# Hybrid GLA and RWKV-7 block with experts: head mean folded into the turn of V, squares read from PSUM, another order of the filler tiles

### What is the reference?

```python
prev = jnp.pad(z_rwkv, ((0, 0), (1, 0), (0, 0)))[:, :-1]
u = z_rwkv + mu * (prev - z_rwkv)                       # the token shift
r, k, v, xw, xa, xg = _split(u, ...)
w_log = -jax.nn.softplus(-(w0 + jnp.tanh(xw) @ w2)) - 0.5
a = jax.nn.sigmoid(a0 + xa @ a2)
g = jax.nn.sigmoid(xg) @ g2
kk = (k * k_k).reshape(hs)
kk = kk / jnp.maximum(jnp.sqrt(jnp.sum(kk * kk, axis=-1, keepdims=True)), 1e-12)
kmod = k * (1.0 + (a - 1.0) * k_a)

def step(state, inp):                                   # state: heads x 64 (of v) x 64 (of k)
    r_t, w_t, k_t, v_t, a_t, b_t = inp
    sa = jnp.einsum('bhij,bhj->bhi', state, a_t)
    state = state * w_t[:, :, None, :] + sa[..., None] * b_t[:, :, None, :] + v_t[..., None] * k_t[:, :, None, :]
    return state, jnp.einsum('bhij,bhj->bhi', state, r_t)

y = rwkv7_scan(rf, decay, kmod, vf, -kk, kk * a)
mean = jnp.mean(y, axis=-1, keepdims=True)              # over the 64 channels of a head
var = jnp.mean(jnp.square(y - mean), axis=-1, keepdims=True)
y = ((y - mean) * lax.rsqrt(var + RWKV_GN_EPS)).reshape(Bn, S, RWKV_WIDTH) * ln_w + ln_b
y = y + (jnp.sum(rf * kmod * r_k, axis=-1, keepdims=True) * vf).reshape(Bn, S, RWKV_WIDTH)
return y * g
```

### What was edited?

V is no longer turned by a transpose but by a product with `centre`, the identity minus 1/64 within each head, so that `y` comes out without its head mean; the mean product and the two VectorE instructions on it are gone, and ScalarE squares `y` from PSUM ahead of its copy. The low-rank products `lw` and `la` are issued in turns. Each GpSimd split is four instructions of a quarter block, and whoever waits for a block still waits for all of it. VectorE runs `shift` of the next round before update 2 in place of after state 2, and `SHARE` puts the tiles that it needs ahead of that point.

```diff
--- before.py
+++ after.py
@@ -55,12 +55,12 @@
 
 
 
-POINTS = ("prep", "pt", "s0", "u1", "s1", "u2", "s2", "u3", "y", "mean", "var")
+POINTS = ("prep", "pt", "s0", "u1", "s1", "u2", "s2", "u3", "y", "var")
 SHARE = (
-    (2, 1, 1, 1, 1, 1, 1, 2, 0, 1, 1),
-    (3, 1, 1, 1, 1, 1, 1, 1, 0, 1, 1),
-    (2, 1, 1, 1, 1, 1, 1, 2, 0, 1, 1),
-    (4, 1, 1, 1, 1, 1, 1, 1, 1, 1, 3),
+    (2, 4, 1, 0, 1, 0, 1, 1, 1, 1),
+    (3, 3, 1, 0, 1, 0, 1, 1, 1, 1),
+    (2, 4, 1, 0, 1, 0, 1, 1, 1, 1),
+    (4, 1, 1, 1, 1, 1, 1, 1, 2, 3),
 )
 VECTOR_SPLITS = (("rk", 0), ("rv", 0))
 
@@ -158,8 +158,6 @@
         if it + 1 < ITERS:
             order.append(("bo", it + 1))
         more("y")
-        order.append(("mean", it))
-        more("mean")
         order.append(("var", it))
         more("var")
     for m in range(KD):
@@ -256,6 +254,7 @@
         below = sb("below", [P, CH])
         upto = sb("upto", [P, CH])
         eye = sb("eye", [P, CH])
+        centre = sb("centre", [P, P])
         upto8 = sb("upto8", [P, P], U8)
         low8 = sb("low8", [P, len(LEVELS), CH], U8)
         up8 = sb("up8", [P, len(LEVELS), CH], U8)
@@ -452,7 +451,7 @@
             if blocks[n] in VECTOR_SPLITS:
                 eng.wait_ge(w_lo_by_vector, VECTOR_SPLITS.index(blocks[n]) + 1)
             else:
-                eng.wait_ge(w_lo_ready, sum(b not in VECTOR_SPLITS for b in blocks[:n + 1]))
+                eng.wait_ge(w_lo_ready, KD // 2 * sum(b not in VECTOR_SPLITS for b in blocks[:n + 1]))
 
         def join(eng, half):
 
@@ -664,7 +663,9 @@
                 n = block_index[(kind, it)]
                 pool.wait_ge(w_hi_ready, n + 1)
                 hi, lo, slot = w_parts(n)
-                pool.tensor_tensor(lo, slot, hi.bitcast(F32), ALU.subtract).then_inc(w_lo_ready, 1)
+                for k in range(0, KD, 2):
+                    pool.tensor_tensor(lo[:, k:k + 2, :], slot[:, k:k + 2, :], hi[:, k:k + 2, :].bitcast(F32),
+                                       ALU.subtract).then_inc(w_lo_ready, 1)
 
             for kind in ("lora", "lr") + ROUND:
                 split_lo(kind, 0)
@@ -876,12 +877,12 @@
                 for h in range(2):
                     name = ("y", it, h)
                     await_filled(act, name)
+                    act.activation(ysd[:, :, CH * h:CH * h + CH], view(name, 4, CH), ACT.Square).then_inc(ysq_ready, 1)
                     drains(act.activation(ys4[:, :, CH * h:CH * h + CH], view(name, 4, CH), ACT.Copy), name)
                 if it + 1 < ITERS:
                     decays(it + 1)
                     bonus_sums(it + 1)
                 more("y")
-                more("mean")
                 await_filled(act, ("var", it))
                 drains(act.activation(y_std, view(("var", it), 512), ACT.Sqrt, bias=epsc[:, 2:3], scale=1.0 / HN), ("var", it))
                 more("var")
@@ -1208,10 +1209,10 @@
                 gla_state(it, 1)
                 state(it, 1)
                 gla_state(it, 2)
+                if it + 1 < ITERS:
+                    shift(it + 1)
                 update(it, 2)
                 state(it, 2)
-                if it + 1 < ITERS:
-                    shift(it + 1)
                 update(it, 3)
                 await_drained(dve, ("gn", it))
                 dve.reciprocal(dsh[:, 4, :], dsh[:, 4, :]).then_inc(gstd_ready, 1)
@@ -1220,13 +1221,8 @@
                     cumulate(it + 1)
                     normalise(it + 1)
 
-                await_drained(dve, ("y", it, 1))
-                name = ("mean", it)
-                await_filled(dve, name)
-                drains(dve.scalar_tensor_tensor(out=ys[:, :, :], in0=view(name, 2, T), scalar=-1.0 / HN, in1=ys[:, :, :],
-                                                op0=ALU.mult, op1=ALU.add), name)
-                dve.tensor_tensor(ysd[:, :, :], ys4, ys4, ALU.mult).then_inc(ysq_ready, 1)
-                dve.wait_ge(ysq_ready, it + 1)
+                for h in range(2):
+                    await_filled(dve, ("y", it, h))
                 if it + 1 < ITERS:
                     second_half(it + 1)
                 if it + 2 == ITERS:
@@ -1243,6 +1239,8 @@
             link(dve.tensor_tensor(diff[:, 1, :], before[:, :], headones[:, :], ALU.mult))
             link(dve.tensor_tensor(upto8[:, :], diff[:, 1, :], ident[:, :], ALU.add))
             link(dve.tensor_tensor(below[:, :], diff[:, 1, 0:CH], diff[:, 1, CH:P], ALU.add))
+            link(dve.scalar_tensor_tensor(out=centre[:, :], in0=headones[:, :], scalar=-1.0 / HN, in1=ident[:, :],
+                                          op0=ALU.mult, op1=ALU.add))
             link(dve.tensor_tensor(eye[:, :], ident[:, 0:CH], ident[:, CH:P], ALU.add))
             link(dve.tensor_tensor(upto[:, :], below[:, :], eye[:, :], ALU.add))
             link(dve.tensor_scalar(ints[:, 4, 0:CH], ints[:, 0, 0:CH], CH - 1, None, ALU.bitwise_and))
@@ -1539,17 +1537,20 @@
                 if it == 0:
                     pe.wait_ge(lora_in, 4 * 16)
                     pe.wait_ge(lora_act, 2)
-                for key in ("lw", "la", "lg"):
-                    name = (key, it)
-                    begin(name)
-                    for j in range(2):
-                        c0 = P * (2 * it + j)
-                        if key == "lg":
-                            last = pe.matmul(view(name, 2, T)[:, j, :], g2[:, c0:c0 + P], ul[:, 1, :], start=True, stop=True)
-                        else:
-                            r = slice(0, 64) if key == "lw" else slice(64, 128)
-                            last = pe.matmul(view(name, 2, T)[:, j, :], w2a2[r, c0:c0 + P], ul[r, 0, :], start=True, stop=True)
-                    end(last, name)
+                for key in ("lw", "la"):
+                    begin((key, it))
+                for j in range(2):
+                    c0 = P * (2 * it + j)
+                    for key, r in (("lw", slice(0, 64)), ("la", slice(64, 128))):
+                        last = pe.matmul(view((key, it), 2, T)[:, j, :], w2a2[r, c0:c0 + P], ul[r, 0, :], start=True, stop=True)
+                        if j == 1:
+                            end(last, (key, it))
+                name = ("lg", it)
+                begin(name)
+                for j in range(2):
+                    c0 = P * (2 * it + j)
+                    last = pe.matmul(view(name, 2, T)[:, j, :], g2[:, c0:c0 + P], ul[:, 1, :], start=True, stop=True)
+                end(last, name)
                 name = ("gl", it)
                 begin(name)
                 await_drained(pe, ("z", "lr", 0, 0))
@@ -1577,14 +1578,19 @@
 
                 more("prep")
                 pe.wait_ge(prepared, it + 1)
-                for kind in "ABKV":
+                for kind in "ABK":
                     name = ("tr", it, kind)
                     begin(name)
                     for jt in range(4):
-                        src = {"A": AR[:, jt, 0, :], "B": ch4["B"][:, jt, :], "K": ch4["K"][:, jt, :],
-                               "V": uv[:, par, jt // 2, P * (jt % 2):P * (jt % 2) + P]}[kind]
+                        src = {"A": AR[:, jt, 0, :], "B": ch4["B"][:, jt, :], "K": ch4["K"][:, jt, :]}[kind]
                         last = pe.transpose(view(name, 4, P)[:, jt, :], src, ident[:, :])
                     end(last, name)
+                name = ("tr", it, "V")
+                begin(name)
+                for jt in range(4):
+                    last = pe.matmul(view(name, 4, P)[:, jt, :], uv[:, par, jt // 2, P * (jt % 2):P * (jt % 2) + P],
+                                     centre[:, :], start=True, stop=True)
+                end(last, name)
                 quarters = ((0, 0), (1, 1), (0, 1), (1, 0))
                 tok = [slice(CH * h, CH * h + CH) for h in range(2)]
                 feat = [slice(HN * hh, HN * hh + HN) for hh in range(2)]
@@ -1744,14 +1750,9 @@
                 if it + 1 < ITERS:
                     bonus(it + 1)
                 more("y")
-                name = ("mean", it)
-                begin(name)
-                await_drained(pe, ("y", it, 1))
-                end(pe.matmul(view(name, 512), headones[:, :], ys[:, :, :], start=True, stop=True), name)
-                more("mean")
                 name = ("var", it)
                 begin(name)
-                pe.wait_ge(ysq_ready, it + 1)
+                pe.wait_ge(ysq_ready, 2 * (it + 1))
                 end(pe.matmul(view(name, 512), headones[:, :], ysd[:, :, :], start=True, stop=True), name)
                 more("var")
 
```

### Where does the old version spend its time?

One profiled execution on the slowest core, in us unless ns is written; L12 is line 12 of the kernel. 1 busy time (PEld: TensorE's weight loads), 2 busy tenths in 40 slices (PEclk: granted clock), 3 DMA queues, 4 the chain that ended last, 5 costly groups with the idle time before them and its releaser, 6 DMA issues.

```text
span 1517.6 us, 22740 instructions
## 1 busy us (share of the span) xinstructions
PE 1331.4 (88%) x9351; PEld 731.3 (48%) x9351; DVE 535.0 (35%) x986; ACT 311.2 (21%) x553; POOL 165.7 (11%) x97
## 2 busy tenths in 40 slices
PE   4889787797999999999988988898999889888986
PEld 4788576685888884333323333332333323233332
DVE  5674856839422131222321222232222213212222
ACT  4554533534321031110100100010010001001101
POOL 2523524423111010000000000000000000000000
PEclk8999998998999999999999999998999999999998
DMA  5412212112126897999999999999999999999993
GB/s 171 139 57 85 84 31 84 57 58 84 58 84 200 316 340 317 406 412 423 427 425 425 425 427 425 424 427 423 426 424 426 426 424 427 425 425 425 426 425 150
DMA packets 92276, 457.64 MB, mean 302 GB/s; under 512 B 7451, under 2 KB 57731, under 8 KB 59411
## 3 DMA queue, kind: packets, MB, share of 16 engines
q1 hardware_dynamic: 92179, 456.19, 74.6%
HBM read 455.12 MB, written 1.05 MB: 301 GB/s over the span
## 4 chain that ended last, share of the span: by engine, by line
PE 44%; DMA 41%; DVE 9%; issue 3%; ACT 2%; POOL 1%; SPq 0%; DVEq 0%; PEldq 0%; ACTq 0%; POOLq 0%
DMA w1s<-in_expert_w_dram 40%; PE pair L1944 14%; PE pair L1530 5%; PE bank L1530 4%; PE bank L1989 4%; PE pair L1627 2%; PE bank L1627 2%; PE bank L1825 2%; PE pair L1825 2%; PE bank L1862 1%; PE pair L1862 1%; PE bank L1907 1%; DVE uv L1047 1%; ACT w_hi L728 1%; DVE uv L1042 1%
## 5 line engine op out<-in xcount | busy, mean ns | idle before, releaser
L1944 PE MATMUL pair<-w1s,xg 128*64 128x512 f32 x2048 | 480.7, 603 | 74.8 <-DMA w1s<-in_expert_w_dram 65.7
L1944 PEld LDWEIGHTS pair<-w1s,xg 128*64 128x64 f32 x2048 | 140.1, 137 | 353.5 <-issue 253.6
L1989 PE MATMUL bank<-w2s,actT 128*64 128x512 f32 x1024 | 227.0, 595 | 0.0
L1393 DVE TENSOR_SCALAR ehot<-headones,same 128x128 fp32r<-128x128 f32 x33 | 9.5, 287 | 391.9 <-PE pair L1944 391.9
L1989 PEld LDWEIGHTS bank<-w2s,actT 128*64 128x64 f32 x1024 | 70.7, 137 | 139.9 <-issue 139.9
L667 POOL TENSOR_TENSOR w_lo<-wring,w_hi 128x2048 fp32r<-128x2048 f32 (+1 forms) x24 | 105.7, 4407 | 203.9 <-ACT w_hi L728 203.9
L1439 DVE TENSOR_TENSOR xs<-xs,pair 128x512 f32<-128x512 f32 x124 | 79.4, 682 | 114.1 <-PE pair L2031 114.1
L947 ACT ACTIVATE work<-work 128x512 f32<-128x512 f32 x32 | 20.2, 632 | 452.1 <-DVE work L1414 452.1
L1404 DVE SCALAR_TENSOR_TENSOR eo_lo<-bank,slot_gate,eo_hi 128x512 fp32r<-128x512 f32 x32 | 24.0, 751 | 192.4 <-ACT eo_hi L956 192.4
L956 ACT ACTIVATE eo_hi<-bank,slot_gate 128x512 fp32r<-128x512 f32 x32 | 22.0, 687 | 288.3 <-PE bank L1989 288.3
L1530 PE MATMUL pair<-hT_hi,w_hi 128*128 128x256 f32 (+1 forms) x208 | 65.9, 317 | 1.4 <-POOL w_lo L667 1.4
(11 more groups left out here) (421 smaller groups left out, 1866.3 us busy)
## 6 DMA issues: line engine op xcount, KB each, us to landing
w1s<-in_expert_w_dram SPq DMA_DIRECT2D x128, 2048.0 KB, 25.0
w2s<-in_expert_w_dram SPq DMA_DIRECT2D x124, 1024.0 KB, 23.2
wring<-in_w_in_dram SPq DMA_DIRECT2D x29, 1024.0 KB, 5.3
wring<-in_w_in_dram SPq DMA_DIRECT2D x8, 512.0 KB, 4.6
wring<-in_w_branch_a_dram SPq DMA_DIRECT2D x4, 1024.0 KB, 7.5
wring<-in_w_branch_b_dram SPq DMA_DIRECT2D x4, 1024.0 KB, 5.2
wring<-in_w_out_dram SPq DMA_DIRECT2D x4, 1024.0 KB, 8.0
w2s<-in_expert_w_dram SPq DMA_DIRECT2D x2, 2048.0 KB, 21.1
```

Source lines behind the costliest of these rows:

```text
L1944: last = pe.matmul(banks[1 + j // 2][64 * (j % 2):64 * (j % 2) + 64, :], x[:, k, :], w1s[:, k, 512 * j:512 * j + 512], start=False, stop=( ...
L1989: last = pe.matmul(banks[5][64 * dh:64 * dh + 64, :], actT[:, 2 * q + b, 64 * half:64 * half + 64], w2[:, f, 512 * dh:512 * dh + 512], sta ...
```

### How fast was the old version?

| what | value |
|---|---|
| time before, median of three (lowest, highest) | 1522.07 us (1516.29, 1526.58) |
| the profiled execution: its time, its span | 1519.6 us, 1517.6 us |
| TensorE busy, weight load busy | 1331.4 us, 731.3 us |
| VectorE, ScalarE, GpSimd busy | 535.0, 311.2, 165.7 us |
| the chain that ended last | TensorE 44%, DMA 41% (expert weights 40%), VectorE 9% |
| 130 to 230 us: TensorE busy, granted clock | 83.58 us, 0.93 |
| 230 to 330 us | 77.93 us, 0.91 |
| 330 to 430 us | 86.90 us, 0.95 |
| 430 to 490 us | 59.82 of 60 us, 1.00 |
| GpSimd, low halves of the weights (24 instructions) | 105.7 us, 4407 ns each |
| one projection tile of 24 products in the rounds | 3.03 us |

### What was predicted before the run?

TensorE, partly waiting for VectorE, was taken to bound the mixers, a DMA weight stream the experts. Terms -20 +8 -6 -4 +3 = -19 us, and -4 for clock and setup, gave 1499 us, range 1483 to 1516.

### Faster or slower?

Run time went down by 0.52%.

| | before | after |
|---|---|---|
| time, median of 20 runs (lowest, highest) | 1521.79 us (1516.29, 1526.58) | 1514.76 us (1507.10, 1520.03) |
| ratio, 95% interval | | 0.9948 (0.9935 to 0.9961) |
| profiled span | 1517.6 us | 1512.5 us |
| waits of TensorE, 130 to 460 us: key squares, bonus products, squares of `y` | 13.9, 10.3, 5.2 us | none, 0.8 us, none |
| the same: rank products | none | 13.8 us |

The kernel became 7 us faster. 1499 us was forecast, with a range of 1483 to 1516: the time lies in the range, but less than a third of the forecast gain of 23 us came.

A forecast was written before the change was run, and what follows sets the result against it.

The forecast's parts named there:

- That time saved in the mixers reaches the end: Experts behind the token mixers: a weight stream on DMA queues starting after them, so time saved ahead reaches the end almost whole.
- TensorE's waits for the next round's key squares (`sq`) and bonus products (`bp`): Token mixers, three rounds: waits of 13.9 and 10.3 us behind `shift`; earlier start and cut splits give 17 to 22 back.
- What is given back: Token mixers: delayed state 2 and the missing tile cost 2 to 3 us per round, 8 us in all.
- the delayed state 2: State 2 now stands behind `shift`, with some 8 us of TensorE work to cover 7 to 10.
- The missing tile between update 1 and state 1: No tile is left between these steps; together with the delayed state 2, 2 to 3 us lost per round.
- The small pieces: Splits cut in four help the earlier `shift`; fewer blocked VectorE steps in the setup, together with the clock, give 4 us.
- The fear that pieces which alternate with VectorE keep the shift near 16 us: Strongest way to slower: `shift` stays long ahead of state 2, weight splits come later; 1527 us; slower by over 1% 0.05.
- The mean: Four rounds: dropping the mean matmul saves about 6 us and most of the 5.2 us squares wait; V costs 3 more.
- V's product: One 128x128 product takes 0.28 us, four transposes 0.44; V costs 0.7 us more a round, 3 us in sum.
- The new order of the low-rank products: TensorE's rank products already run side by side, four in 1.06 us, so their new order gives nothing.
- The clock: Fewer gaps lift TensorE's granted clock from 0.91 to 0.95; together with shorter blocked VectorE steps in the setup, 4 us.

### Why was the prediction only partly right?

**The main cause.** The change won 7 us as the difference of two larger effects. Cutting GpSimd's splits in four won about 15 us (on top of the mean part), and taking the mean out of V with the squares read from PSUM 4 to 5: with these two alone the kernel took 1501.5 us against 1519.7 of before (ratio 0.9876). The early shift with the new tile order and the new order of the low-rank products then cost 11 us: the whole change took 1514.8 us (ratio 0.9948). The cause of that loss that a run isolates is the place of `shift` ahead of update 2. VectorE frees the PSUM banks of update 2 only behind the whole shift, the next round's low-rank products need these banks, and TensorE stood 4.6 us there in each of three rounds. With `shift` moved by that one step, behind update 2, and nothing else touched, these waits were gone and the kernel took 1502.7 us (ratio 0.9875, 0.9855 to 0.9895). Not all of the 13.8 us were saved: 10.0 came back at update 3, whose state VectorE adds behind the shift. The rest of the 11 us are shorter waits at the ends of the rounds (11.8 us against 15.6) and some 3 us less busy time of TensorE at a higher clock.

**That time saved in the mixers reaches the end: right.** From the variance product of the last round to the end, all eight kernels took 1055 to 1058 us.

**TensorE's waits for the next round's key squares (`sq`) and bonus products (`bp`), forecast 17 to 22 of 24 us back: the waits went, but the early shift was not what paid.** In the changed kernel they fell from 24.2 to 0.8 us. But with the shift at its old place, and the rest of the change kept, the key squares waited 2.1 us, the bonus products 15.2, and the kernel was faster by 5 us (1508.7 us, ratio 0.9914 against 0.9948; the intervals overlap by 0.0005). With mean and pieces alone it was faster by 11. Nor is a vanished wait time won: with `shift` behind update 2 none of the two waits is left, with mean and pieces alone they are 18.0 us, and both kernels take the same time (0.9875 and 0.9876). In place of the 18.0 us the first of them has the 10.0 at update 3, longer waits elsewhere, and 3.7 us more TensorE busy time up to the last variance product. The forecast booked the sum of the vanished waits to the earlier start and saw only small change for what stands in the way of it: 20 us less, 8 given back, so 12 won. Measured against mean and pieces alone, the early shift with the new orders lost 11.

**What is given back, forecast 8 us in three rounds: this is the step that failed.** It named the delayed state 2 and asked how much TensorE work covers it, some 8 us. The cover was sized right, and so was the shift: TensorE reached the low-rank products 5.2 us after the shift began (233.0 to 238.2), they take 2.8 us when nothing slows them, which makes 8.0 up to state 2, and the shift took 9.3 us, inside the forecast 7 to 10. With update 2's own 0.6 us behind the shift, state 2 alone would have waited some 2 us a round (an estimate from these numbers; no run has other banks). But the first thing that waits is not state 2, it is the low-rank products ahead of it, and not for data but for a bank: 4.6 us a round, 13.8 in sum, and the slower clock behind it came on top. The missing tile between update 1 and state 1 cost 0.8 us in sum. Where one round passes into the next TensorE waited 15.6 us (4.8 for GpSimd's low halves, 3.6 for the operand `chK`, 7.2 at the first gate tile, which stands for the join) against 7.8 before (low halves 1.4, ScalarE's copy `tmB` 2.0, the first gate tile 4.4). The forecast has no term for that.

**The small pieces, forecast as part of 4 us beside the shift's help: mis-sized.** The forecast read right that the two VectorE steps of 4.96 and 4.80 us in the old kernel's shift were blocked by a GpSimd split. It took the pieces as a help to that one shift, where they help steps all over the mixers. With the mean part in place, the pieces cut the last multiply-adds of the shift from 17.0 to 6.1 us in sum, but also `km` from 12.3 to 8.4 and the masked copies into `mG` from 8.6 to 4.5, while `sq` grew from 2.8 to 6.6. Undoing the pieces alone cost 19 us in the changed kernel (1533.4 us) and 20 us with the shift behind update 2 (1522.0 against 1502.7); adding them to the mean part won 15. VectorE's busy time to the last round's variance product fell by 15.3 us for them, and that stretch by 18.8, of which 12.7 were idle time of TensorE and 6.1 its busy time, at a granted clock of 0.95 against 0.92. The fear that pieces which alternate with VectorE keep the shift near 16 us did not come true: 9.3 us. (Its price was also added up wrongly: 8 us a round more over three rounds gives 1523 us, not 1527.) That the low halves come later did: TensorE's wait for them grew from 1.4 to 4.8 us. The Trainium skill, "SBUF — State Buffer", section "Who interferes with whom", says that a VectorE instruction with two SBUF inputs and a GpSimd instruction that reads SBUF cannot run together, and that the second to issue is blocked until the first is done. The traces agree: the subtract of two SBUF inputs that started 0.3 us behind a 4.7 us split took 4.96 us and ended within 0.6 us of it, and four steps got through while four pieces ran. Scalings of one SBUF tensor were held as well: two that take 0.74 us undisturbed took 4.86 during a whole split.

**The mean, forecast 6 and 4 less 3, so 7 us: right way, a little large.** The mean part alone gave a ratio of 0.9974 (0.9960 to 0.9988), 2 to 6 us. The wait for the squares went (5.2 us), but part of the time came back at the first gate tile, 4.4 to 7.2 us. The 3 us less of TensorE work (6 for the mean product, less 3 for V) do not show: its busy time up to the last variance product rose by 2 us, at a granted clock of 0.92 against 0.93. The traces do not show where the rest of the gain was made. V's product itself took 1.0 us a round at the higher clock against 0.44 for the transposes, 0.6 more where 0.7 was forecast. The new order of the low-rank products was forecast to give nothing; no run has it by itself. It claims both banks before it issues `lw`, which put `lw` behind the same wait.

**The clock, forecast to rise from 0.91 to 0.95: it did not.** The 0.91 is that of 230 to 330 us, where the changed kernel has 0.90. From 130 to 430 us it fell from 0.93 to 0.91. These lines are of before, of the changed kernel, and of the kernel with mean and pieces alone:

```profile
130.00:430.00 300.00, 248.41 (x3480) 218.12 (x3477) 189.47 (x268) 125.86 (x210) 105.88 (x52) 0.93 0.23 68
```

```profile
130.00:430.00 300.00, 253.85 (x3518) 224.76 (x3513) 177.17 (x271) 127.93 (x215) 119.52 (x94) 0.91 0.22 68
```

```profile
130.00:430.00 300.00, 260.62 (x3597) 230.45 (x3598) 178.54 (x272) 132.28 (x223) 117.62 (x97) 0.95 0.23 73
```

Behind each of the three stalls of 4.6 us the products ran at the lower level (1.2 of 2.4 GHz): in round 1 the same two `lg` products (two passes each) took 2.07 us, and 1.13 without the stall. With `shift` behind update 2 the mean clock of this stretch was 0.94, with mean and pieces alone 0.95. The stalls are not all of it: with the shift at its old place it was 0.93, and with the mean part alone, which has no such stall but waits of up to 9.6 us elsewhere, it was 0.91 as in the changed kernel.

**What stays open.** Of the 11 us between mean and pieces alone and the whole change, the runs do not part the new tile order from the rest for certain: with the new order and `shift` at its old place the kernel took 1508.7 us, 6 more than without it by the ratios (0.9914 and 0.9876), but the intervals overlap. One wait goes with the new tile order: TensorE stands for ScalarE's copy `gpart` for 4.4 to 4.7 us in the five kernels that have it and for 1.4 us in the three that have the old one. And `shift` behind update 2 was 6 us faster than at its old place (0.9875 against 0.9914, intervals just overlapping) and no faster than mean and pieces alone; no run has `shift` behind update 2 with the old tile order.

### What carries over to other kernels?

When work is moved ahead in an in-order engine, list everything that it now stands in front of, with the buffers that those steps free, and look up who claims these buffers next; the cover is the time to the first claim, not to the first use of the data. A long instruction on GpSimd is best priced by the VectorE steps that it can hold up, and cut, even where GpSimd itself gets slower by it: here its consumers waited 1 to 2 us more, and the kernel won 15 to 20. A wait that a trace shows is not yet time to win: a kernel with 18 us of them and one with none took the same time. A change with several parts that moves the time little may hide a good part: here two of its parts alone gave 18 us, and all together 7.

### What was not expected of the hardware?

Splitting 24 GpSimd subtracts into 96 raised GpSimd's busy time by 20 to 24 us (their own from 105.7 to 130.0 between the kernels before and after) and still took 15 to 20 us off VectorE's busy time in all three pairs of runs. And TensorE's clock fell behind short idle stretches in a dense stream: behind 4.59 us without work the low-rank products took 5.2 us, from 242.8 to 248.0, where they took 2.8 in the kernel without that stall. So the stall cost half as much again by the clock, in these products alone. A wait of 3.1 us in another kernel (the one with `shift` behind update 2) was followed 1.1 us later by products of 0.41 us where their like took 0.28.
